# Latent attention: low values in the turned key rows' columns, two passes over the shares, halves added

## What was changed

The values' high parts are written to columns 0 to 63 of Vh, and their low parts to columns 64 to 127 of the same tile. Two passes (with Hh and with Hl) then give the high values' product in rows 0 to 63 and the low values' product in rows 64 to 127. ScalarE copies the lower half to scratch, VectorE adds the upper half from PSUM, ScalarE takes the high part of the sum, and VectorE the low part, both from scratch and behind the shares' parts of the following head. The product of low shares and low values, left out before, is in the sum now.

```diff
+def latent_output(v, head):
+    rows, M = slice(64 * (head % 2), 64 * (head % 2) + 64), v["M"]
+    return rows, M[rows, 2 * SEQ:3 * SEQ], M[rows, 3 * SEQ:4 * SEQ]
 # ScalarE
+    def high_head_values():
+        b = tiles.look(act)
+        act.activation(Vh[:, 0:4, 0:64], psum[:, b, :].rearrange("p (a d) -> p a d", d=P)[:, :, 64:128], ACT.Copy).then_inc(v["high_done"], 1)
+    def small_output(head):
+        b = tiles.look(act)
+        act.activation(latent_output(v, head)[1], psum[64:128, b, :], ACT.Copy).then_inc(v["high_done"], 1)
     def high_output(head):
-        b = tiles.look(act)
-        rows = slice(64 * (head % 2), 64 * (head % 2) + 64)
-        act.activation(Gh[rows, head // 2, X0:TOK], psum[64:128, b, :], ACT.Copy).then_inc(v["high_done"], 1)
+        rows, _, whole = latent_output(v, head)
+        act.wait_ge(v["output_joined"], counts.joined.next())
+        act.activation(Gh[rows, head // 2, X0:TOK], whole, ACT.Copy).then_inc(v["high_done"], 1)
...
         if before:
-            high_output(h - 1)
+            small_output(h - 1)
         if more:
             tiles.skip(1)
             keys_and_raw_values(h + 1)
-        high_values()
+        high_head_values()
         if more:
             high_queries()
         for qt in range(4):
             high_weights(qt)
+        if before:
+            high_output(h - 1)
         if more:
             next_weights()
     take_twin(3)
+    small_output(7)
     high_output(7)
 # TensorE
         for kt in range(4):
-            mm = mm3(dst, (Vh[:, kt, :], Vl[:, kt, :]), tuple(x[:, 2 * kt:2 * kt + 2, 0:CTX] for x in (Hh, Hl)), kt == 0, kt == 3)
+            for x in (Hh, Hl):
+                mm = pe.matmul(dst, Vh[:, kt, :], x[:, 2 * kt:2 * kt + 2, 0:CTX], start=kt == 0 and x is Hh, stop=kt == 3 and x is Hl)
 # VectorE
+    def low_head_values():
+        b = look()
+        high()
+        tt(Vh[:, 0:4, 64:128], psum[:, b, :].rearrange("p (a d) -> p a d", d=P)[:, :, 64:128], Vh[:, 0:4, 0:64].bitcast(F32), ALU.subtract)
+        free(b)
+        dve.sem_inc(v["values_ready"], 1)
-    def low_output(head):
+    def whole_output(head):
         b = look()
         high()
...
+        _, small, whole = latent_output(v, head)
+        tt(whole, psum[0:64, b, :], small, ALU.add)
+        free(b)
+        dve.sem_inc(v["output_joined"], 1)
+    def low_output(head):
+        rows, _, whole = latent_output(v, head)
+        high()
+        tt(Gl[rows, head // 2, X0:TOK], whole, Gh[rows, head // 2, X0:TOK].bitcast(F32), ALU.subtract)
...
         if before:
-            low_output(h - 1)
+            whole_output(h - 1)
         if more:
             rotate()
             low_keys()
-        low_values()
+        low_head_values()
         if more:
             low_queries()
         for qt in range(4):
             low_weights(qt)
         dve.sem_inc(v["low_ready"], 1)
+        if before:
+            low_output(h - 1)
     raw_queries()
     for_pe()
+    whole_output(7)
     low_output(7)
     for_pe()
```

More of the change, by code:

```diff
@@ L69, in __init__ @@
         self.high_done, self.low_ready, self.raw_done, self.turned_ready = Count(), Count(), Count(), Count()
-        self.operands_ready, self.values_ready = Count(), Count()
+        self.operands_ready, self.values_ready, self.joined = Count(), Count(), Count()
         self.output_done, self.roots_done, self.diag_ready, self.scaled = Count(), Count(), Count(), Count()
@@ L200, in build @@
         keys_scaled = sem("keys_scaled")
+        output_joined = sem("output_joined")
         conv_ready, conv_step, conv_done = sem("conv_ready"), sem("conv_step"), sem("conv_done")
```

## The computation

```python
def _mla_branch(c_q, c_kv, k_pe, q_norm, kv_norm, w_uq, w_ukv, cos, sin):   # 8 heads, 64 + 32 wide, values 64 wide
    q = (_rms(c_q, q_norm) @ w_uq).reshape(b, s, MLA_HEADS, MLA_NOPE + MLA_ROPE)
    q = jnp.concatenate([q[..., :MLA_NOPE], _apply_rope(q[..., MLA_NOPE:], cos, sin)], axis=-1)
    kv = (_rms(c_kv, kv_norm) @ w_ukv).reshape(b, s, MLA_HEADS, MLA_NOPE + MLA_V)
    k_nope, v = kv[..., :MLA_NOPE], kv[..., MLA_NOPE:]
    def attend(qblk):
        sc = jnp.einsum('bqhn,bkhn->bhqk', qn, k_nope) + jnp.einsum('bqhr,bkr->bhqk', qp, k_pe)
        p = jax.nn.softmax(sc.astype(jnp.float32) * scale, axis=-1).astype(v.dtype)
        return jnp.einsum('bhqk,bkhv->bqhv', p, v)
```

## Baseline

| what | value |
|---|---|
| median of 3 runs | 4108.6 us (4106.99 to 4111.36) |
| profiled execution's span | 4105.7 us |
| PE busy (matmul) | 3914.7 us, 95% |
| PEld busy (weight load) | 3301.4 us, 80% |
| DVE busy | 1970.6 us, 48% |
| POOL busy | 1744.0 us, 42% |
| ACT busy | 1489.8 us, 36% |

### Its profile

The page is one execution under the profiler, slowest core; times in us unless marked ns, Lnnn a source line. Parts: engine busy times, 40 slices in busy tenths (PEclk is TensorE's granted clock), DMA queues, the critical chain, the costliest instruction groups (busy, mean ns, idle before and its releaser), DMA issues.

```text
span 4105.7 us, 58595 instructions
## 1 busy us (share of the span) xinstructions
PE 3914.7 (95%) x20636; PEld 3301.4 (80%) x20636; DVE 1970.6 (48%) x3203; ACT 1489.8 (36%) x2438; POOL 1744.0 (42%) x2117
## 2 busy tenths in 40 slices
PE   7999999999989989999999999999989999999998
PEld 6887899999877768887777788788867777887887
DVE  5566552333456663335647623622466475225225
ACT  3222221111245532223646633322255465333223
POOL 2122133333321026665642354566646423545665
PEclk9999999999989999999999999999999999999999
DMA  4444211121110013222121122222211211322222
GB/s 175 153 140 138 90 57 62 62 66 61 52 36 21 16 44 103 97 97 88 42 77 57 57 98 91 74 98 97 92 62 42 77 55 64 103 87 77 95 96 98
DMA packets 92843, 328.30 MB, mean 80 GB/s; under 512 B 10336, under 2 KB 12640, under 8 KB 92640
## 3 DMA queue, kind: packets, MB, share of 16 engines
q1 hardware_dynamic: 91024, 323.61, 23.9%
q10 hardware_dynamic: 1616, 1.90, 0.2%
HBM read 323.38 MB, written 2.10 MB: 79 GB/s over the span
## 4 chain that ended last, share of the span: by engine, by line
issue 44%; PE 28%; POOL 23%; DVE 4%; ACT 1%; POOLq 0%; DMA 0%; DVEq 0%; SPq 0%; ACTq 0%
POOL Wl L277 22%; PE psum L1255 9%; PE psum L1256 8%; PE psum L1257 8%; PE psum L1417 1%; PE psum L1295 1%; POOL stage L313 0%; DVE hand L2202 0%; DVE S L2202 0%; POOLq L284 0%; DVE Ph L2211 0%; PE psum L1459 0%; DVE Pl L2451 0%; DVE Ql L3221 0%; PE psum L1312 0%
## 5 line engine op out<-in xcount | busy, mean ns | idle before, releaser
L277 POOL TENSOR_TENSOR Wl<-raw,Wh 128x256 fp32r<-128x256 f32 x2040 | 1625.7, 828 | 2312.2 <-ACT Wh L439 2312.2
L439 ACT ACTIVATE Wh<-raw 128x1024 fp32r<-128x1024 f32 x510 | 540.0, 1059 | 1594.2 <-PE psum L1257 1570.8
L1255 PE MATMUL psum<-Hh,Wh 128*128 128x512 f32 (+1 forms) x2704 | 1029.2, 381 | 42.2 <-DVEq L2245 13.4
L1256 PE MATMUL psum<-Hl,Wh 128*128 128x512 f32 (+1 forms) x2704 | 1011.2, 374 | 0.0
L1257 PE MATMUL psum<-Hh,Wl 128*128 128x512 f32 (+1 forms) x2704 | 1010.2, 374 | 0.0
L1255 PE MATMUL psum<-Gh,Wh 128*128 128x512 f32 (+3 forms) x2032 | 748.5, 368 | 12.4 <-DVE Gl L2935 4.5
L1257 PE MATMUL psum<-Gh,Wl 128*128 128x512 f32 (+3 forms) x2032 | 743.5, 366 | 0.0
L1256 PE MATMUL psum<-Gl,Wh 128*128 128x512 f32 (+3 forms) x2032 | 743.3, 366 | 0.0
L1255 PEld LDWEIGHTS psum<-Hh,Wh 128*128 128x128 f32 x2704 | 515.3, 191 | 145.5 <-issue 48.1
L1257 PEld LDWEIGHTS psum<-Hh,Wl 128*128 128x128 f32 x2704 | 514.6, 190 | 71.2
L1256 PEld LDWEIGHTS psum<-Hl,Wh 128*128 128x128 f32 x2704 | 515.2, 191 | 67.6 <-issue 1.3
(11 more groups left out here) (366 smaller groups left out, 4538.1 us busy)
## 6 DMA issues: line engine op xcount, KB each, us to landing
raw<-in_wstream SPq DMA_DIRECT2D x510, 512.0 KB, 3.4
stage<-in_ada SPq DMA_DIRECT2D x80, 512.0 KB, 4.4
M<-in_ada SPq DMA_DIRECT2D x16, 512.0 KB, 6.4
X<-in_xT SPq DMA_DIRECT2D x4, 512.0 KB, 9.2
out<-X SPq DMA_DIRECT2D x8, 256.0 KB, 2.0
X<-in_ctxT SPq DMA_DIRECT2D x4, 256.0 KB, 8.7
M<-in_memT ACTq DMA_DIRECT2D x1, 1024.0 KB, 5.3
M<-in_axial ACTq DMA_DIRECT2D x1, 512.0 KB, 3.4
```

The costliest lines, as they stand in the source:

```text
L277: pool.tensor_tensor(Wl[:, s, c], raw[:, s, c], Wh[:, s, c].bitcast(F32), ALU.subtract).then_inc(v["w_low"], 1)
L439: act.activation(Wh[:, s], raw[:, s], ACT.Copy).then_inc(v["w_high"], 1)
L1255: pe.matmul(dst, a[0], b[0], start=first, stop=False)
L1256: pe.matmul(dst, a[0], b[1], start=False, stop=False)
```

## Forecast, written ahead of the run

VectorE's chain, not TensorE, was taken to bound a full head; about +1 us over twelve full heads and -3.6 us at outputs 6 and 7 of two layers gave about -2.5 us: 4106 us, between 4098 and 4114.

## Timing with the edit

Run time stayed within half a per cent, up by 0.19%.

The changed kernel takes 4116.82 us (median of 20 runs, 4111.05 to 4123.81) beside 4108.15 us before (20 runs), a ratio of 1.0019 with a 95% interval of 1.0012 to 1.0026: slower by about 8.7 us, and outside the forecast range of 4098 to 4114 us. TensorE has less to do, and the heads become longer.

A forecast was written before the change was run, and what follows sets the result against it.

The forecast's parts named there:

- Which engine sets the head: Per-head loop of the latent attention: VectorE's almost gapless chain, not the nearly full TensorE, closes the 13.60 us cycle.
- The ends of the stage: Outputs 6 and 7 of two layers, where no next head is prepared: TensorE keeps its 0.91 us each, -3.6 us.
- The net of a full head: Gains against additions in each of twelve full heads: about zero, -0.1 to +0.3 us, taken as +1 us in all.
- Gains of 0.6 to 0.8 us on the chain: VectorE's chain per head: shorter wait ahead of Kl (0.32 us) and halved Vl (about 0.25 of 0.67 us).
- the wait ahead of Kl: VectorE's wait before Kl, 0.32 us: all that VectorE sees of the removed third pass.
- The moved subtraction at 0.7 to 0.9 us: Gl's subtraction, moved behind Hl directly ahead of the maxima, reads SBUF alone, costs 0.7 to 0.9 us, delays the exps.
- The addition in the old subtraction's place, at no cost: VectorE's addition of the output takes the place of the old subtraction for Gl, 0.69 us.
- The other side: Moved subtraction and join cost 0.8 us more than they free per full head: 4118 us; slower had chance 0.13.
- The prediction's price of 0.91 us for an SBUF-only operation: Basis for the moved subtraction's cost on VectorE: the SBUF-only product took 0.91 us in the profile before.

## Afterwards

### Why the prediction was wrong

The forecast was 4106 us, no difference; the measured time was 4116.8 us against 4108.15, slower by 0.19% (0.12 to 0.26%).

**The main cause.** The change moves the subtraction that makes the low part of a head's output (Gl) to VectorE's tightest place: behind the last low part of the shares and ahead of the maxima, from which exps, reciprocals, rotation and the next head's operands all follow. It lengthens that link by 0.88 to 1.17 us in each full head, and a full head goes from 13.6 to 14.7 us. With this subtraction left out and all else kept, a head took 13.5 us and the kernel 4104.3 us; with it moved to the next head, into a wait for ScalarE's exps, a head took 13.3 us and the kernel 4103.7 us, 0.12% faster than before (0.02 to 0.21%). With the operation gone from that place nothing of the loss is left, and the scheme itself has a small gain. About half of the loss (0.55 of 1.07 us a head) needs a second thing beside it, ScalarE's copy for Gh in front of the high parts of the weights: with these two exchanged and the subtraction left where it is, a head took 14.13 us.

**Which engine sets the head: right.** The prediction said that VectorE's chain, not TensorE, closes the cycle, although TensorE is 93% busy there, and that the 14.6 us of matmuls taken away would mostly not be seen. TensorE's idle time in five heads rose from 4.7 to 11.5 us, and a third pass put back onto TensorE left the head at 14.68 us. That the same holds for the kernel before was not tried by itself; its head became at most 0.3 us shorter in the two kernels that took TensorE's pass away and put nothing in front of the maxima.

**The ends of the stage: right.** It gave 0.91 us each for the outputs of heads 6 and 7 in two layers, 3.6 us; the traces show 3.7 us.

**The net of a full head: wrong, and this is the step that failed.** It was put at -0.1 to +0.3 us; over the twelve cycles it was 11.6/12 = +0.97 us. Three terms were mis-sized, and one was not seen:

- *Gains of 0.6 to 0.8 us on the chain.* They were 0.33 us: 0.26 from the halved low part of the values, as forecast, but 0.07 from the wait ahead of Kl. The wait was 0.32 us, and 0.25 us stay in every full head of the changed kernel, with what Kl needs from ScalarE done 1.3 us before (2019.84 against 2021.12). Only what exceeds that was there to win.
- *The moved subtraction at 0.7 to 0.9 us.* It adds 0.88 and 1.17 us in turn, since it falls into GpSimd's split of the weights. Begun at 2010.90 us, it took 1.13 us; moved to where it meets no split, the same operation took 0.69 us.
- *The addition in the old subtraction's place, at no cost.* It costs 0.20 us: the old operation released its PSUM bank itself, while the new one is followed by two signals that are instructions of their own. With the release in the operation this distance was 0.71 us, from 0.92 us.
- *Not seen: ScalarE's copy for Gh in front of the weights' high parts.* It moves GpSimd's split back by 0.7 us against the maxima (it starts 1.3 us ahead of them, and 2.0 us with the copy behind), so that VectorE's small product of maxima and roots (128x2) takes 0.72 us instead of the 0.16 us it would have had. With the two ScalarE operations exchanged, the product took 0.16 us, the head 14.13 us and the kernel 4109.5 us. The prediction had followed VectorE's and TensorE's orders through a whole cycle and left ScalarE's and GpSimd's out.

With 0.15 us for the small product in its place, the terms give +0.90 and +1.19 us, the lengths measured. They cannot be taken one by one, though. The same kind of subtraction put into the kernel before made a head only 0.42 us longer (14.03 us), since the delay let the maxima escape the split (0.56 to 0.16 us); the changed kernel's copy on ScalarE undid just that.

The other side, as the prediction put it (the moved subtraction and the join cost 0.8 us more than is freed, 4118 us), is what happened, 0.97 us and 4116.8 us. Its 4118 us left out the 3.6 us gained at the ends; with them, 0.8 us a head makes 4114.6 us, so that it came so near in time is partly luck. The prediction's own sum with the measured net gives 4108.6 + 11.6 - 3.6 = 4116.6 us: one term carries the whole miss.

**What stays open.** The latent stages of the two traces account for +5.1 us, the medians differ by 8.7 us (4.9 to 10.7). The changed kernel's trace has the luck of one cycle from head 0 to head 1 at full granted clock (12.79 us, against 14.8 to 15.2 us in three of its variants); without it the stages would come to an estimated 7.1 to 7.5 us. How often either kernel has that luck one trace of each cannot tell. The first latent head starts anywhere within 6.4 us in eight traces, by work that no kernel here changed; why was not tried.

### What to carry to other kernels

When one engine closes a loop, count every operation that a change puts on it at its place in the order, not only its length: 0.7 us of work cost 0.88 to 1.17 us directly ahead of the maxima and nothing in a wait for another engine. Of a wait that a change might shorten, ask first how much of it other operations in the same trace have too when nothing is missing (0.25 us here), and count only the rest. And follow the order of the engines that seem free as well: a 0.6 us copy on ScalarE moved GpSimd's work onto VectorE's. Before the rest of a difference between two traces is given to a change, look at the granted clock of each stretch: here one cycle was 2.5 us shorter, with a granted clock that stayed at 1.00 in it.

### What the runs showed of the hardware

GpSimd's split and VectorE's operations on two SBUF operands exclude each other for whole operations. A product of 128x2 numbers took 0.16 us, or 0.56 or 0.72 us when it began during GpSimd's subtraction, and ended within 0.02 us of it. It can lose its turn more than once: within a split of two blocks of weights it took 2.02 us (1936.50 to 1938.52) and was done with the last of the subtractions of 0.74 us each (1938.50), though others had ended at 1937.10 and 1937.80. The four subtractions of GpSimd took 2.82 us where only the small product met them, and 3.28 us where VectorE's SBUF-only subtraction fell among them; one of them then took 1.19 us instead of 0.74. The Trainium skill's page "SBUF — State Buffer", section "SBUF: two separate sides", says that the pair of ports shared by the two is a lock held for the whole instruction, and names VectorE operations with two SBUF inputs against a GpSimd operation that reads SBUF. The rows of the split agree, but for the 2.02 us: there the product also lost to subtractions that started behind it.

The rows of GpSimd's scaling of the shares, one tensor operand and a column of factors, 1.56 us each, do not. A 64x512 subtraction took 0.69 us at 2012.81 us, amid a run of such scalings (2011.55 to 2018.01 us). In the first layer of four kernels the 32x512 product with the cosines took 0.91 or 0.92 us whenever it began 0.31 or 0.32 us behind the start of the first scaling, and 0.68 us when it began 0.67 or 1.49 us behind it. These rows fit a scaling that holds VectorE back near its start, by 0.24 us here, and not for its whole length. The prediction's price of 0.91 us for an SBUF-only operation was itself that of a held one. Why the split and the scaling differ no run here shows.

A signal that is an instruction of its own, behind a VectorE operation, delays the next one by about 0.1 us. From start to start of operations of 0.68 or 0.69 us, each waited for to its end, it was 0.72 us with no signal between (2012.81 to 2013.53), 0.83 us with one (2019.35 to 2020.18) and 0.92 us with two (2018.43 to 2019.35); with the release in the operation it was 0.71 us.

TensorE's granted clock fell to 0.50 (1.2 GHz) in all ten cycles in which it had waited 2.06 or 2.07 us at head 0, for 3 to 3.5 us. In three of the six with a wait of 0.68 us it stayed at 1.00, and in three it fell later.
